# Two projections by seven half-size products, attention in blocks of 4 rows by 16 columns, and another order of the expert stages' first and last transfers

## The edit

1. `Products` is replaced by `PairProducts` in the Hyena and delta input stages. Two weight tiles, the two halves of the 1024 inner rows and the two halves of the tokens form a 2 x 2 by 2 x 2 product of blocks, which is made by seven block products (Winograd's form of Strassen's scheme) in place of eight. GpSimd makes the four sums of weights for each pair of tiles, VectorE makes the four sums of xT once; ScalarE copies four of the products and VectorE adds them to the others.
2. In the delta stage the reciprocal of the norms is taken of 1024 values laid over 128 partitions, which go out to DRAM and come back twice, in place of a 128 x 1024 tile; the small gates are made by 512-column products.
3. Attention's 96 steps take 4 rows by 16 columns of queries against 8 or 12 rows (half of the steps each) by 32 columns of keys, 256 or 384 in place of 512. The values are laid out for this by 16 transfers for each pair of heads, and bias and mask come as full tables.
4. The router stage loads gate weights and half of the up weights, the expert stage the other half after the first gather, and the down weights after the first products. x is loaded back at the end of the expert stage in place of the next one.

```diff
+class PairProducts:
+
+
+    P1, P2, P4, P5, P6, P3, P7 = range(7)
+
+    def __init__(self, s, rhs, tiles):
+        self.rhs, self.tiles, self.units = rhs, tiles, len(tiles) // 2
+        self.KH = rhs.shape[1] // 2
+        assert rhs.shape[2] == 2 * BANK and len(tiles) % 2 == 0
+        self.wbuf = [s.sb(f"w{b}", [P, 2 * self.KH, 2, P]) for b in range(2)]
+        self.S = s.sb("S", [P, 4, self.KH, P])
+        self.T = s.sb("T", [P, 4, self.KH, BANK])
+        self.part = s.sb("part", [P, 4, BANK])
+        self.acc = s.ps("acc", [P, 4, BANK])
+        self.w_loaded = [s.sem(f"w_loaded{b}") for b in range(2)]
+        self.products, self.parts, self.combined, self.sums_ready, self.x_sums, self.s_chain = (
+            s.sem(n) for n in ("products", "parts", "combined", "sums_ready", "x_sums", "s_chain"))
+
+    def width(self, u):
+        return self.tiles[2 * u].shape[2]
+
+    def banks(self, u):
+
+        return ((0, 1, 2, 3), (1, 3, 2, 0), (3, 0, 2, 1))[u % 3]
+
+    def load(self, sp, u):
+        if u >= 2:
+            sp.wait_ge(self.products, 7 * (u - 2) + 3)
+            sp.wait_ge(self.sums_ready, u - 1)
+        for a in range(2):
+            sp.dma_start(self.wbuf[u % 2][:, :, a, 0:self.width(u)], self.tiles[2 * u + a]).then_inc(self.w_loaded[u % 2], 16)
+
+    def wait_for(self, eng, i):
+
+        eng.wait_ge(self.combined, 4 * (i // 2) + 2 + 2 * (i % 2))
+
+    def multiply(self, pe, i):
+
+        u, second = divmod(i, 2)
+        n, KH = self.width(u), self.KH
+        w, x = self.wbuf[u % 2], self.rhs
+        X, Y, V, W = self.banks(u)
+        lo, hi = slice(0, KH), slice(KH, 2 * KH)
+
+        def product(bank, a, b, first, last):
+            for k in range(KH):
+                mm = pe.matmul(self.acc[0:n, bank, :], a[:, k, 0:n], b[:, k, :], start=(first and k == 0), stop=(last and k == KH - 1),
+                               skip_group_check=True)
+            mm.then_inc(self.products, 1)
+
+        if not second:
+            pe.wait_ge(self.w_loaded[u % 2], 32 * (u // 2 + 1))
+            pe.wait_ge(self.combined, max(4 * u - 3, 0))
+            product(X, w[:, lo, 0, :], x[:, lo, 0:BANK], True, True)
+            pe.wait_ge(self.combined, max(4 * u - 2, 0))
+            product(Y, w[:, hi, 0, :], x[:, hi, 0:BANK], True, True)
+            pe.wait_ge(self.combined, max(4 * u - 1, 0))
+            pe.wait_ge(self.x_sums, 3)
+            product(V, w[:, hi, 1, :], self.T[:, 3], True, True)
+        else:
+            pe.wait_ge(self.combined, 4 * u)
+            pe.wait_ge(self.sums_ready, u + 1)
+            pe.wait_ge(self.x_sums, 4)
+            product(W, self.S[:, 0], self.T[:, 0], True, True)
+            pe.wait_ge(self.parts, 4 * u + 1)
+            product(X, self.S[:, 1], self.T[:, 1], False, True)
+            pe.wait_ge(self.parts, 4 * u + 2)
+            product(W, self.S[:, 3], x[:, hi, BANK:2 * BANK], False, True)
+            pe.wait_ge(self.parts, 4 * u + 3)
+            product(X, self.S[:, 2], self.T[:, 2], False, True)
+
+    def keep_part(self, act, u, j):
+
+        X, Y, V, W = self.banks(u)
+        n = self.width(u)
+        act.wait_ge(self.products, 7 * u + (self.P1, self.P5, self.P6, self.P7)[j] + 1)
+        act.activation(self.part[0:n, j, :], self.acc[0:n, (X, W, X, X)[j], :], ACT.Copy).then_inc(self.parts, 1)
+
+    def keep_parts(self, act, i):
+        for j in (range(1, 4) if i % 2 else range(1)):
+            self.keep_part(act, i // 2, j)
+
+    def combine_x(self, dve):
+
+        link = Chain(dve, self.x_sums)
+        x, T, KH = self.rhs, self.T, self.KH
+        lo, hi, t_lo, t_hi = slice(0, KH), slice(KH, 2 * KH), slice(0, BANK), slice(BANK, 2 * BANK)
+        link(dve.tensor_tensor(T[:, 0], x[:, lo, t_hi], x[:, lo, t_lo], ALU.subtract))
+        link(dve.tensor_tensor(T[:, 1], x[:, hi, t_hi], T[:, 0], ALU.subtract))
+        dve.tensor_tensor(T[:, 3], x[:, hi, t_lo], T[:, 1], ALU.subtract).then_inc(self.x_sums, 1)
+        dve.tensor_tensor(T[:, 2], x[:, hi, t_hi], x[:, lo, t_hi], ALU.subtract).then_inc(self.x_sums, 1)
+
+    def combine_w(self, pool, u):
+
+        if u >= self.units:
+            return
+        n, KH = self.width(u), self.KH
+        lo, hi = slice(0, KH), slice(KH, 2 * KH)
+        a = lambda rows, f: self.wbuf[u % 2][:, rows, f, 0:n]
+        S = [self.S[:, j, :, 0:n] for j in range(4)]
+        link = Chain(pool, self.s_chain, 2 * u)
+        pool.wait_ge(self.w_loaded[u % 2], 32 * (u // 2 + 1))
+        if u:
+            pool.wait_ge(self.products, 7 * u)
+        link(pool.tensor_tensor(S[0], a(lo, 1), a(hi, 1), ALU.add))
+        pool.tensor_tensor(S[2], a(lo, 0), a(lo, 1), ALU.subtract)
+        link(pool.tensor_tensor(S[1], S[0], a(lo, 0), ALU.subtract))
+        pool.tensor_tensor(S[3], a(hi, 0), S[1], ALU.subtract).then_inc(self.sums_ready, 1)
+
+    def combine(self, dve, u, j, out):
+
+        X, Y, V, W = self.banks(u)
+        n = self.width(u)
+        if j < 2:
+            dve.wait_ge(self.products, 7 * u + (self.P2, self.P3)[j] + 1)
+        dve.wait_ge(self.parts, 4 * u + (1, 3, 4, 4)[j])
+        dve.tensor_tensor(out, self.acc[0:n, (Y, W, V, X)[j], :], self.part[0:n, (0, 2, 3, 1)[j], :], ALU.add).then_inc(self.combined, 1)
...
-    R = T // GW
+    QR, QC_, KC, KR = 4, 16, 32, 12
+    GROUPS, BLOCKS = T // (GW * QR), GW // QC_
+    R = GROUPS * BLOCKS
+    KEYS = KR * KC
+    COLUMN = [min(max(b * QC_ - WIN_W // 2, 0), GW - KC) for b in range(BLOCKS)]
     W = out_rows.shape[0]
     PAIRS = W // P
     NT = T // P
...
+    def window(n):
+
+        g, b = divmod(n, BLOCKS)
+        first = min(max(g * QR - WH // 2, 0), GRID - WH)
+        inner = 0 < g < GROUPS - 1
+        return g, b, first, KR if inner else WH, 1 if inner else 0, QR if g == 0 else 0
...
                 def shift_v(j):
                     sp.wait_ge(projected, 3 * j + 3)
-                    ve, vo = ves[j % 2], vos[j % 2]
-                    sp.dma_start(vo[0:GW], ve[GW:P, 0:NT - 1, :]).then_inc(vo_loaded[j % 2], 16)
-                    sp.dma_start(vo[GW:P], ve[0:GW, 1:NT, :]).then_inc(vo_loaded[j % 2], 16)
+                    ve, vt = ves[j % 2][:].rearrange("p (g a) v -> p a g v", a=2), vts[j % 2]
+                    for b in range(BLOCKS):
+                        for r in range(QR):
+                            at = r % 2 * GW + COLUMN[b]
+                            sp.dma_start(vt[r * KC:(r + 1) * KC, b], ve[at:at + KC, r // 2]).then_inc(vo_loaded[j % 2], 16)
...
                 def score(g):
                     j, n = divmod(g, R)
-                    c0 = first_row[n] * GW
+                    _, b, first, rows, _, _ = window(n)
                     if n == 0:
                         pe.wait_ge(projected, 3 * j + 2)
                     pe.wait_ge(maxima, max(g - 1, 0))
                     for h in range(2):
                         r = slice(h * DH, (h + 1) * DH)
-                        mm = pe.matmul(sp_[r, g % 2, :], qs[j % 2][r, n * GW:(n + 1) * GW], ks[j % 2][r, c0:c0 + WH * GW], start=True, stop=True)
+                        q = qs[j % 2][r, n * GW:(n + 1) * GW]
+                        k = in_grid(ks[j % 2][r, :])[:, first:first + rows, COLUMN[b]:COLUMN[b] + KC]
+                        mm = pe.matmul(sp_[r, g % 2, 0:rows * KC], q, k, start=True, stop=True)
...
-                    for i in range(4):
+                    for i in range(window(g % R)[3] // QR):
...
                     for h in range(2):
-                        for i in range(4):
-                            v = ves[j % 2][:, f // 2 + i, :] if f % 2 == 0 else vos[j % 2][:, f // 2 + i, :]
-                            mm = pe.matmul(op[h * DH:(h + 1) * DH, b, 0:GW], v[:, h * DH:(h + 1) * DH],
-                                           pt[:, b, i, h * GW:(h + 1) * GW], start=(i == 0), stop=(i == 3))
+                        for i in range(rows // QR):
+                            mm = pe.matmul(op[h * DH:(h + 1) * DH, buf, 0:GW], vts[j % 2][:, b, first // QR + i, h * DH:(h + 1) * DH],
+                                           pt[:, buf, i, h * GW:(h + 1) * GW], start=(i == 0), stop=(i == rows // QR - 1))
...
                 def add_mask(j):
                     dve.wait_ge(bias_loaded[j % 2], 16 * (j // 2 + 1))
-                    bv = bss[j % 2][:].rearrange("p (r k) -> p r k", k=GW)
-                    dve.tensor_tensor(bv, bv, mk[:].rearrange("p (a k) -> p a k", a=1).to_broadcast([P, ND, GW]), ALU.add).then_inc(biased, 1)
+                    bv = bss[j % 2]
+                    link(dve.tensor_tensor(bv[:, :, 1, :], bv[:, :, 0, :], mk[:, :, 1, :], ALU.add))
+                    dve.tensor_tensor(bv[:, :, 0, :], bv[:, :, 0, :], mk[:, :, 0, :], ALU.add).then_inc(biased, 1)
...
+        self.x_tm, self.x_back = x_tm, x_back
+
+    def load_x(self, sp, x_rows):
+        sp.dma_start(self.x_tm[:], x_rows.rearrange("(n p) d -> p n d", p=P)).then_inc(self.x_back, 16)
+
+    def load_gate(self, sp, b, e):
```

(169 more changed lines are left out.)

268 lines of the change are left out of this document (141 added, 127 removed).

## The program it belongs to

```python
def neighbourhood_attention(q, k, v, rpb):          # q: (B, R=16 rows, W=64 columns, H, Dh)
    span = 2 * WIN_W                                # 32 key columns for a block of 16 query columns
    cb_start = np.clip(np.arange(n_cb) * WIN_W - WIN_W // 2, 0, W - span)
    key_cols = cb_start[:, None] + np.arange(span)[None, :]
    col_in = (kc >= col_start[..., None]) & (kc < col_start[..., None] + WIN_W)
    def row_block(r):
        rs = jnp.clip(r - win_h // 2, 0, R - win_h) # 8 key rows around row r
        s = jnp.einsum('bjqhd,brjkhd->bhjqrk', q_blk, k_blk) + rpb_c[dr]
        s = jnp.where(col_in[:, :, None, :], s, -jnp.inf)
        p = jax.nn.softmax(s.reshape(B, H, n_cb, WIN_W, win_h * span), axis=-1)
        return jnp.einsum('bhjqrk,brjkhd->bjqhd', p, v_blk)

def even_mixer(x, w_in, ...):                       # delta rule: 1536 columns q, k, v and 512 of a gate
    proj = x @ w_in
    qkv = jax.nn.silu(dwconv_centred(dn_qkv, dn_conv))
    q, k = l2_normalize(q), l2_normalize(k)         # over 128 channels of a head

def odd_mixer(x, w_in, ...):                        # Hyena: 3072 columns and 1024 of a gate
    proj = x @ w_in
    xv = dwconv_centred(xv, conv_w, conv_b)

def moe(x, ...):                                    # tokens sorted by expert, blocks of one expert each
    hb = jax.nn.silu(xb @ w_gate[e]) * (xb @ w_up[e])
    return hb @ w_down[e]
```

## Where the time went without the edit

| what | us |
|---|---|
| median of three runs | 6253.41 (6244.82 to 6260.09) |
| profiled execution, its own time | 6245.01 |
| its span in the trace | 6243.2 |
| TensorE busy (matmuls) | 5230.3, 84% of the span |
| VectorE, ScalarE, GpSimd busy | 2227.5, 1176.0, 288.8 |
| granted TensorE clock, mean | 0.908 of full speed |

### Profiler output for the unedited kernel

One profiled execution on the slowest core, in us unless ns is written; L12 is line 12 of the kernel. 1 busy time (PEld: TensorE's weight loads), 2 busy tenths in 40 slices (PEclk: granted clock), 3 DMA queues, 4 the chain that ended last, 5 costly groups with the idle time before them and its releaser, 6 DMA issues. The chain is left out here.

```text
span 6243.2 us, 99428 instructions
## 1 busy us (share of the span) xinstructions
PE 5230.3 (84%) x41825; PEld 2772.8 (44%) x41825; DVE 2227.5 (36%) x3636; ACT 1176.0 (19%) x1965; POOL 288.8 (5%) x300
## 2 busy tenths in 40 slices
PE   7999848995997673899599989999499998967788
PEld 4554422233357531232244459999344443322243
DVE  2333430003206643000471755666432320433331
ACT  1222200001212220010231322222211112412111
POOL 0000000001010000000100000000000000211100
PEclk9999969996998786999798999999799999988899
DMA  3101156663235526674321242322501222568721
GB/s 114 40 21 33 71 213 250 228 231 118 62 104 144 153 87 253 223 270 178 112 85 51 101 138 62 74 63 63 203 27 31 70 72 98 194 238 281 242 79 53
DMA packets 551386, 800.73 MB, mean 128 GB/s; under 512 B 171048, under 2 KB 302504, under 8 KB 550504
## 3 DMA queue, kind: packets, MB, share of 16 engines
q1 hardware_dynamic: 487080, 628.59, 30.4%
q0 software_dynamic: 26240, 95.43, 4.4%
q10 hardware_dynamic: 37696, 71.31, 3.1%
HBM read 1360.29 MB, written 199.75 MB: 250 GB/s over the span
## 5 line engine op out<-in xcount | busy, mean ns | idle before, releaser
L158 PE MATMUL hi_acc<-xT,hi_w 128*128 128x512 f32 x1024 | 446.3, 595 | 6.9 <-DMA hi_w<-in_odd_w_in 6.9
L158 PEld LDWEIGHTS hi_acc<-xT,hi_w 128*128 128x128 f32 x1024 | 193.8, 191 | 243.4 <-issue 236.0
L158 PE MATMUL ri_acc<-xT,ri_w 128*128 128x512 f32 (+1 forms) x576 | 254.8, 601 | 10.1 <-DMA ri_w<-in_even_w_in 10.1
L510 PE MATMUL na_acc<-xT,na_w 128*128 128x512 f32 x448 | 219.3, 637 | 40.6 <-DMA na_w<-in_na_w_in 34.6
L158 PE MATMUL di_acc<-xT,di_w 128*128 128x512 f32 x512 | 226.8, 602 | 7.8 <-DMA di_w<-in_even_w_in 7.8
L732 PE MATMUL op_acc<-op_w,op_m 128*128 128x512 f32 x512 | 224.6, 594 | 0.0
L158 PE MATMUL mi_acc<-xT,mi_w 128*96 128x512 f32 (+1 forms) x512 | 224.2, 598 | 0.0
L3925 PE MATMUL le_gp<-le_g,xT 128*128 128x512 f32 x512 | 220.9, 592 | 0.0
L627 DVE SCALAR_TENSOR_TENSOR na_e<-na_s,na_bs 128x512 f32<-128x512 f32 x96 | 66.4, 692 | 361.2 <-PE na_t L534 309.0
L158 PEld LDWEIGHTS ri_acc<-xT,ri_w 128*128 128x128 f32 (+1 forms) x576 | 109.1, 191 | 155.5 <-issue 145.3
L1276 PE MATMUL moe1e_u_ps<-moe1w_wu,moe1e_xb 128*32 128x512 f32 x1280 | 146.2, 610 | 24.0 <-DMA moe1w_wu<-in_exp_w_up 15.2
(11 more groups left out here) (694 smaller groups left out, 9054.4 us busy)
## 6 DMA issues: line engine op xcount, KB each, us to landing
x_tm<-in_exp_w_gate SPq DMA_DIRECT2D x80, 2048.0 KB
xT<-in_exp_w_gate SPq DMA_DIRECT2D x80, 2048.0 KB
moe0w_wu<-in_exp_w_up SPq DMA_DIRECT2D x80, 2048.0 KB
moe0e_wd<-in_exp_w_down SPq DMA_DIRECT2D x80, 2048.0 KB
moe1w_wu<-in_exp_w_up SPq DMA_DIRECT2D x80, 2048.0 KB
moe1e_wd<-in_exp_w_down SPq DMA_DIRECT2D x80, 2048.0 KB
scratch_rk_f<-ri_out POOLq DMA_DIRECT2D x8, 2048.0 KB, 7.0
sc_rx<-scratch_rk_f SPq DMA_DIRECT2D x32, 512.0 KB, 5.4
```

The lines of the kernel that those rows point to most:

```text
L158: mm = pe.matmul(self.acc[i % 2][0:n, h * BANK:(h + 1) * BANK], self.wbuf[i % 3][:, k, 0:n], self.rhs[:, k, h * BANK:(h + 1) * BANK], star ...
L510: mm = pe.matmul(acc[:, h * BANK:(h + 1) * BANK], wt[:, u, :], xT[:, u, h * BANK:(h + 1) * BANK], start=(u == 0), stop=(u == KD - 1))
```

## Measured

Faster: a run takes 1.6% less time than it did.

The kernel after takes 6149.74 us (median of 4, 6145.74 to 6156.26) against 6254.4 us before: a ratio of 0.9835, 95% interval 0.9818 to 0.9852. That is 104.7 us or 1.65% less; 191 were forecast, and the range (6000 to 6135) misses it. A change is called faster here from 2% on, so this one counts as the same, to which the forecast gave 0.02. The profiled execution took 6145.95 us, with a span of 6144.2 us.

A forecast was written before the change was run, and what follows sets the result against it. TensorE was taken to bound the three stages that lose arithmetic. Attention 90, Hyena 54, delta 33 and experts 18 sum to 195 us, 6253 to 6058; the forecast said 6062, between 6000 and 6135.

The forecast's parts named there:

- Hyena projections, forecast 54 us: Hyena input stage: seven products for eight take an eighth of 446.3 us, 56 us; 54 us counted for the stage.
- The strongest rival: Projection stages: GpSimd's sums on the path at four times 1.77 us lose 427 us, ending near 6485; slower given 0.04.
- Delta projections, forecast 33 us: Delta input stage: 28 us from seven products for eight, plus shorter reciprocals and cheaper small gates; 33 us counted.
- Attention, forecast 90 us: Attention steps: on average 320 keys for 512 shrink scores, turning and mixing to 0.625, 97 of 258.9 us; 90 counted.
- the 7 us for everything else: Attention: what more transfers, larger masks and a four-part copy of queries give back of the 97 us, leaving 90.
- Expert layers, forecast 18 us less: Two expert stages: earlier gather (TensorE waited 26.9 us), later down weights, x back earlier; 9 us each, 18 together.

## Looking back

### Why the forecast had the direction right and twice the size

- **The main cause of the 104.7 us is the two new projection stages: seven products in place of eight in both, and cheaper gates in the delta stage.** With these stages alone put into the kernel before it took 6156.4 us against 6253.8, 97 us less, of which 80 lie in the two stages themselves. The new attention and the new order of the experts' transfers, forecast at 108 us together, brought almost nothing: attention got 11.6 us shorter and the stretches with the experts 8.4 us longer.
- **Hyena projections, forecast 54 us, measured 55.** They were bound by TensorE before and after: its matmuls went from 1024 to 896 and their busy time from 446.3 to 390.4 us, the eighth that was forecast, and the stage from 487.5 to 432.5 us. The strongest rival, that GpSimd's additions beside a busy VectorE take four times as long and lie on the path, did not come about: four additions took 6.7 us for a pair of tiles, under the 10.5 us that three products cover.
- **Delta projections, forecast 33 us, measured 23.** The forecast had 28 us for the products and 5 for the reciprocals and gates. TensorE's busy time in the stage fell by 42 us, from 270.1 to 228.4: 26 in the products and some 18 in the gates. But waits took nearly half of it back: 15.1 us for the last normalized tiles, where the kernel before had none, and 10.2 us for the first two weight tiles, which now come together, in place of 7.8 for the first one. Which part of the new way of normalizing makes the tiles late was not tested. Waits of the kernel after, 3060 to 3335 us:

```profile
PE di_t L2614 <- DVE di_c L2704: 15.1, 3, 7.4
...
PE di_acc L213 <- DMA di_w<-in_even_w_in: 10.2, 1, 10.2
```

- **Attention, forecast 90 us, measured 11.6: the step that failed.** The forecast took the arithmetic (97 us) off a stage bound by TensorE and let more transfers, larger masks and the queries' copy give back 7 us together; that the weights could come later had no term in it. Most of the arithmetic did come off: scores, turning and mixing took TensorE 177.1 us in place of 258.9, 82 us less. They did not shrink in proportion to the keys: a matmul of scores over 256 keys took 402 ns, one over 512 took 614. What failed above all is the 7 us for everything else. The sixteen small transfers that lay out the values take 0.67 us each to issue, they stand ahead of the next pair's weights on the same queue, and TensorE waited 83.5 us for weights in place of 26.2. With the sixteen issued from GpSimd's queue the kernel took 6087.5 us in place of 6149.7, and attention was 73.7 us shorter than before, 16 short of the forecast. With the weights issued ahead of the sixteen it took 6053.7 us, and attention was 109.5 us shorter. That is more than the forecast, but not for its reason: this order also takes away the 26.2 us wait that the kernel before had, and most of the time that TensorE ran at 1.2 GHz behind such waits, which the kernel before had too.
- **Expert layers, forecast 18 us less, measured 8.4 more.** The wait for the gather did shrink, from 26.9 to 14.7 us, but most of it moved to the weights that now come later: in the first layer, up to the first down products, TensorE waited 36.4 us for gather and weights together, in place of 41.8, and these products started only 2.7 us earlier, counted from the router (108.8 us against 111.5). The DMA engines were full in either kernel: their share was 1.03 to 1.05 in three of the first stretches of 20 us. At the other end the load of x, issued ahead of the last results' stores, held them up: 27.4 us from the last matmul to the first addition in place of 22.5. With x loaded in its old place it was 22.3 again. The forecast had taken both ends for a gain of 9 us a layer.
- **Not foreseen: two untouched scans got 11.6 us shorter** (790.4 to 778.8). They took 781.4 us in the kernel before with the new projection stages alone, and 778 to 782 in all five profiles with these stages; but there is one profile without them, and everything behind the Hyena inputs, also untouched, ranges from 965.9 to 976.8 us over the six. So a link with the new projections is likely and not shown, and the cause stays open.

### What to carry to other kernels

Count the issues of a queue like arithmetic: a transfer's landing time is not its price when something that a busy engine needs stands behind sixteen of them. Put the loads that the bound engine needs next ahead of those that can wait. A wait ended by a DMA is worth its length only if the DMA engines have room: at a share of 1.0 an earlier place for one transfer was here a later one for another.

### What the runs showed of the hardware

- A transfer of 64 KB over 32 partitions within SBUF took SyncE 0.67 us to issue (10.67 us for sixteen) and 2.0 us from issue to landing; GpSimd issued sixteen in 8.66 us.
- GpSimd's additions slow VectorE. The convolution's step of 1024 columns, 1285 ns in the Hyena inputs before, took 1283 to 3034 ns in the kernel after, 1882 on average: two such steps in a row took 2.61 us with no addition beside them (4818.7 us) and 5.04 us with additions beside nearly all of them (4823.4 us). Of the four additions there the middle two took 2.14 and 2.25 us, the others 1.27. VectorE had room for it in the Hyena inputs (185 us busy of 422); in the delta inputs the normalizing step went from 1226 to 1752 ns on average. The Trainium skill (GPSIMD Engine Reference, 1. Specifications) names SBUF interfaces that GpSimd shares with VectorE, with contention for instructions that read two inputs from SBUF; these steps do, and the traces agree.
- The two granted clocks showed within one stage: 1.00 of 2.4 GHz before a wait of 14.2 us, 0.56 on average in it (0.50 in its later part), 0.63 in the 5.6 us behind it, and 1.00 again.
